# Gathering the first four experts' rows with the selection as weights, then transposing

**Profiler page.** How to read it: one execution, slowest core, us unless ns; L and a number is a source line. 1 busy time by engine, 2 the same in 40 slices (tenths; PEclk the granted TensorE clock), 3 DMA queues, 4 the chain that set the end, 5 groups by cost and what they waited for, 6 DMA issues and landing times. The chain is left out here.

```text
span 1497.9 us, 21301 instructions
## 1 busy us (share of the span) xinstructions
PE 1218.1 (81%) x9334; PEld 814.6 (54%) x9334; DVE 425.9 (28%) x975; ACT 294.1 (20%) x663; POOL 35.1 (2%) x42
## 2 busy tenths in 40 slices
PE   6999999997788777676769999998967757766755
PEld 6786758574455445343428875766544434433422
DVE  3677102342121121220214684125212202112122
ACT  3464102120011111100113551222101000100111
POOL 0210000000000000000000400000000000000000
PEclk9999999998899989987879999999989888888887
DMA  9434545369999999999996232873999999999995
GB/s 319 159 102 152 202 172 216 125 266 425 420 427 420 426 426 426 426 427 426 427 351 231 99 133 92 321 288 126 421 427 428 426 426 426 427 426 428 427 427 232
DMA packets 75147, 484.92 MB, mean 324 GB/s; under 512 B 15284, under 2 KB 21676, under 8 KB 48172
## 3 DMA queue, kind: packets, MB, share of 16 engines
q1 hardware_dynamic: 75052, 483.52, 79.4%
HBM read 481.41 MB, written 2.10 MB: 323 GB/s over the span
## 5 line engine op out<-in xcount | busy, mean ns | idle before, releaser
L1578 PE MATMUL ps<-ring,xnT 128*32 128x256 f32 x2688 | 325.3, 483 | 142.4 <-DMA ring<-in_moe_w 60.4
L1578 PEld LDWEIGHTS ps<-ring,xnT 128*32 128x32 f32 x2688 | 159.0, 134 | 244.8 <-issue 215.5
L1578 PE MATMUL ps<-arena,xnT 128*32 128x256 f32 x912 | 150.9, 497 | 50.6 <-DMA ring<-in_moe_w 47.3
L1070 PE MATMUL ps<-xnT,ring 128*128 128x256 f32 (+1 forms) x768 | 172.4, 384 | 1.5 <-ACT xnT L423 1.0
L1070 PEld LDWEIGHTS ps<-xnT,ring 128*128 128x128 f32 (+1 forms) x768 | 142.5, 188 | 29.1 <-issue 5.4
L1931 DVE SCALAR_TENSOR_TENSOR arena<-arena,ps 128x256 f32<-128x256 f32 x32 | 13.5, 422 | 483.7 <-ACT arena L1877 483.7
L1877 ACT ACTIVATE arena<-ps 128x256 f32<-128x256 f32 x32 | 12.3, 384 | 588.1 <-PE ps L1578 588.1
L1596 PEld LDWEIGHTS ps<-arena,xn 128*128 128x128 f32 x448 | 109.3, 335 | 10.8 <-issue 10.5
L1596 PE MATMUL ps<-arena,xn 128*128 128x128 f32 x448 | 113.3, 406 | 0.0
L1578 PEld LDWEIGHTS ps<-arena,xnT 128*32 128x32 f32 x912 | 67.9, 136 | 80.3 <-issue 74.5
L1945 DVE COPY arena<-ps 32x256 f32<-32x256 f32 x128 | 54.3, 424 | 170.5 <-PE ps L1585 169.7
(11 more groups left out here) (286 smaller groups left out, 1255.8 us busy)
## 6 DMA issues: line engine op xcount, KB each, us to landing
ring<-in_moe_w SPq DMA_DIRECT2D x122, 2048.0 KB, 31.2
arena<-in_moe_w SPq DMA_DIRECT2D x46, 2048.0 KB, 33.7
const<-in_moe_w SPq DMA_DIRECT2D x11, 2048.0 KB, 33.9
ring<-in_w_in SPq DMA_DIRECT2D x10, 2048.0 KB, 8.6
arena<-in_moe_w SPq DMA_DIRECT2D x13, 1024.0 KB, 24.1
const<-in_moe_w SPq DMA_DIRECT2D x13, 1024.0 KB, 26.3
ring<-in_ca_wkv SPq DMA_DIRECT2D x6, 2048.0 KB, 12.5
ring<-in_w_out SPq DMA_DIRECT2D x4, 2048.0 KB, 8.4
```

Source lines behind the costliest of these rows:

```text
L1070: ins = pe.matmul(ps[0:m, 4 + n % 2, b * T:(b + 1) * T], w[:, k, c0 + b * P:c0 + b * P + m], xnT[:, k, :], start=(k == 0), stop=(k == NK - 1))
L1578: ins = pe.matmul(out, lhs(e, k), half_of(s, k, fh), start=(k == 0), stop=(k == NK - 1))
```

**Timings so far.**

- median of three runs: 1499.59 us (1494.42, 1499.76 the others)
- profiled execution: 1499.69 us, span 1497.9 us
- mean granted TensorE clock: 0.915
- PE busy (matmuls): 1218.1 us, 81%
- DVE busy (VectorE): 425.9 us, 28%
- ACT busy (ScalarE): 294.1 us, 20%
- HBM over the span: 323 GB/s

**Task.**

```python
group_p = softmax(xt @ wg + bg); gp, gi = top_k(group_p, 1)
e_logits = (xt @ we + be) of the chosen group
ep, ei = top_k(softmax(e_logits), 2)
gates = gp * ep / sum(ep)
...
xb = xt[buf_tok].reshape(n_blocks, MOE_BLOCK, d)      # the rows of each expert
hid = silu(xblk @ w1[eid]) * (xblk @ w3[eid])
yb  = hid @ w2[eid]                                   # then scattered back by gate
```

**Patch.** The selection becomes the weights and the normalised rows the moving operand, in passes of 512 contiguous columns. The result then has the slots on the partitions, so it is copied from PSUM to SBUF (half by ScalarE, half by VectorE, into `ysb`), turned by eight transposes into banks 3 and 1, and evacuated with the gain as before. In VectorE's program the copy stands right after the second selection and the evacuation keeps its place behind the overflow table. The first expert waits for both evacuations.

```diff
@@ router_act
         act.wait_ge(*past("gather", 1))
-        gather_evac_act(act, FIRST_ROWS[0], 0, 0).then_inc(S["gather_act"], 1)
-    FIRST_ROWS = (0, 5)
+        act.activation(ysb[:, 0:512], ps[:, FIRST_ROWS[0], :], ACT.Copy).then_inc(S["gather_act"], 1)
+        act.wait_ge(*past("gather", 3))
+        gather_evac_act(act, FIRST_TURNED[0], 0, 0).then_inc(S["gather_act"], 1)
+    FIRST_ROWS, FIRST_TURNED = (0, 5), (3, 1)
@@ router_vec
         select(1)
 
+        vec.wait_ge(*past("gather", 2))
+        vec.tensor_copy(ysb[:, 512:], ps[:, FIRST_ROWS[1], :]).then_inc(S["gather_vec"], 1)
         vec.wait_ge(*past("rank_mm", 3))
...
         vec.tensor_copy(ov_int[:, 0:1], ov_table[:, NE - 1:NE]).then_inc(S["ov_known"], 1)
-        vec.wait_ge(*past("gather", 2))
-        vec.tensor_tensor(stage[:, 0, 4:8, :], gathered(FIRST_ROWS[1]),
+        vec.wait_ge(*past("gather", 4))
+        vec.tensor_tensor(stage[:, 0, 4:8, :], gathered(FIRST_TURNED[1]),
                           gains[:, 3, 4:8].unsqueeze(2).to_broadcast([P, 4, P]), ALU.mult).then_inc(S["gather_vec"], 1)
@@ gather_tile
-        for k in range(4):
-            ins = pe.matmul(gathered(FIRST_ROWS[half])[:, k, :], xn[:, tt, 4 * half + k::NK], sel[:, tt, :],
-                            start=(tt == 0 and k == 0), stop=(tt == NT - 1 and k == 3))
+        ins = pe.matmul(ps[:, FIRST_ROWS[half], :], sel[:, tt, :], xn[:, tt, half * 512:(half + 1) * 512],
+                        start=(tt == 0), stop=(tt == NT - 1))
@@ router_pe
         for half in range(2):
             gather_tile(pe, 1, half)
+        pe.wait_ge(*past("gather_act", 1))
+        pe.wait_ge(*past("gather_vec", 1))
+        for half in range(2):
+            for k in range(4):
+                ins = pe.transpose(gathered(FIRST_TURNED[half])[:, k, :], ysb[:, 4 * half + k::NK], ident)
+            ins.then_inc(S["gather"], 1)
@@ experts_pe
-            pe.wait_ge(*past("gather_act", 1))
-            pe.wait_ge(*past("gather_vec", 1))
+            pe.wait_ge(*past("gather_act", 2))
+            pe.wait_ge(*past("gather_vec", 2))
```

More of the change, by code:

```diff
@@ L194 @@
              logits_sb=(1, 1), group_exp=(1, 1), gate_exp=(2, 2), rank_mm=(3, 3), routed=(2, 2), ov_start=(2, 2),
-             x_turn=(8, 8), x_chosen=(8, 8), wge_scaled=(1, 1), sel=(2, 2), gather=(2, 2), gather_act=(1, 1),
-             gather_vec=(1, 1), act_step=(1, 1), vec_step=(77, 77), x_w1=(16, 16), x_w3=(16, 16), x_tanh=(16, 16),
+             x_turn=(8, 8), x_chosen=(8, 8), wge_scaled=(1, 1), sel=(2, 2), gather=(4, 4), gather_act=(2, 2),
+             gather_vec=(2, 2), act_step=(1, 1), vec_step=(77, 77), x_w1=(16, 16), x_w3=(16, 16), x_tanh=(16, 16),
              x_gated=(16, 16), x_h=(16, 16), x_hT=(16, 16), x_hTsb=(16, 16), x_y=(32, 32), x_yact=(32, 32),
```

**Outcome.** The edit hardly moved the run time (+0.29%).

| | before | changed |
|---|---|---|
| median of 13 runs | 1498.68 us | 1501.72 us |
| lowest and highest | 1494.42, 1500.04 | 1500.82, 1503.55 |
| ratio, 95% interval | | 1.0029 [1.0021, 1.0038] |
| profiled execution, span | 1499.69 us, 1497.9 us | 1501.72 us, 1500.0 us |
| mean granted TensorE clock | 0.915 | 0.909 |

The ratio times 1498.7 is 4.3 us; the medians are 3.0 us apart, the profiled spans 2.1 us.

The account below looks back on a forecast made before the run. Once the experts start, transfers bound the kernel, restarting when the first expert matmuls free a slot, so the router stage counts in full. Layer 1 +2.5 and layer 0 +0.2 gave +2.7 us: 1502.3 us, range 1497 to 1506.

Parts of the forecast that it names:

- The path: Router, gather, evacuation, first expert matmul: a microsecond there is a microsecond at the end.
- The order of VectorE: Layer 1 after the selection: gather, copy, overflow table, evacuation in series, 6.6 us against 5.1 before, +1.5.
- The first tile's gather: Layer 1, ahead of the last logits: shortens by about 1 us, of which 0.8 is gained.
- Layer 0: PE's key matmuls hold the gather back, the selection comes earlier, and the sum is +0.2 us.
- The clock in layer 1: At granted clock 0.54, wide matmuls +1.7 us, slow first experts about 1.8; either may not come, so +2.5 for the layer.
- The total: Both layers together +2.7 us, or 0.2%, giving 1502.3 us; within 0.5% given 0.93.
- The strongest way to slower: Clock at 0.54 through gather, transposes and first pairs, both layers: 3.5 us more in each, 1507.5 us; slower given 0.05.

**Why the prediction was right, and what it had wrong in size.**

The slowdown has two causes of about the same size, and taking away either one ends it. The times below are those of whole runs, or of the stage from the last loads that the attention output frees to the first slot that an expert frees, in one profiled execution. The first products are the first expert matmuls, up to that slot. Fillers are unused matmuls of 512 columns into a free PSUM bank, put where TensorE was idle.

The first cause is VectorE's program order. The new copy, which has to wait for the gather, stands ahead of the overflow table, so 3.1 us of table work that used to run under the gather now stand between the gather and the experts. The transposes hide a part of it: the first expert starts 1.72 us later in layer 0 and 0.90 in layer 1 than with the copy behind the table. With the copy put behind the table the kernel took 1496.69 us, a ratio of 0.9991 to before where the changed kernel has 1.0029. With only that order imposed on the kernel before, by one added wait, it took 1506.42 us, a ratio of 1.0074.

The second cause is TensorE's low clock in layer 1, which the narrow gather did not feel. The wide gather took 3.78 us at a granted clock of 0.50 where it took 1.98 at 1.00, and the first products 5.74 us where they had taken 3.97. With the order left as it is and six fillers in layer 1 the kernel took 1497.93 us, a ratio of 1.0002. With fillers and the better order it took 1495.96 us, a ratio of 0.9988, and layer 1's stage 19.53 us against 19.76 before.

By the stages of the profiles, the wide gather with the copy behind the table made layer 0 3.45 us shorter than before and layer 1, at the low clock, 3.56 us longer. The late table then added 3.28 us in layer 0 and 0.56 in layer 1. The sum is the 3.95 us by which the changed kernel's stages are longer.

- **The path.** The prediction said that a microsecond in the router stage is one at the end, since the weight stream starts again only when the first experts free a slot. Right: the profiled stages grew by 3.95 us, and the ratio of the times is worth 4.3 us.
- **The order of VectorE.** It said that copy, table and evacuation would follow the gather in series. Right: the table ran from 1041.16 to the evacuation at 1044.29, 3.13 us, against 3.2 forecast. The Trainium skill, "TensorE: Matmul & The Clock Gate", section "Architectural detail: the array is 16× 32×32, not 1× 128×128", states that VectorE's queue is strictly first in, first out. By that the table cannot pass the waiting copy; the trace agrees, as VectorE stood idle for 3.87 us with the table's work behind it.
- **The first tile's gather.** Expected to give back 0.8 us by letting the last logits start earlier. Measured: the second selection of layer 1 ended 9.74 us after the last attention loads instead of 10.71, so 0.97.
- **Layer 0.** Expected +0.2 for the stage, measured -0.17. The clock was 1.00 up to the experts. TensorE is busy there with the next layer's key matmuls, and since the first tile's gather ahead of them is shorter, the second one began 1.90 us earlier, 11.87 us after the last attention loads instead of 13.77. It then took 1.92 us up to VectorE's copy, where the narrow one had taken 3.91 up to its evacuation. The two savings, 3.89 us, pay for the 3.72 us that copy, late table and evacuation add.
- **The clock in layer 1: the term that was too small.** The prediction put 1.7 us on a wide gather at the low level and 1.8 on the first expert products, and then took only about half of the two, because both might come or not: +2.5 us for the layer. Both came in the profiled execution. The gather took 1.80 us more than at the full level, the first products 1.77 us more than before, and the layer cost 4.12 us. With 0.7 + 1.7 + 1.8 the full sum of its own terms would have been 4.2.
- **The total.** The forecast was +2.7 us; the medians are 3.0 us apart, but the stages 3.95 and the ratio 4.3. That 1502.3 us came within 0.6 us of the measured 1501.72 is in part luck: the forecast stood on a median of 1499.59 us for the kernel before, which over 13 runs was 1498.68.
- **The strongest way to slower,** the low clock in both layers at 1507.5 us, did not come, since layer 0's gather and transposes ran at 1.00. Its first products took 5.53 us, as before. The 1.8 us that this rival put on them could not come on top: they were already slow in the kernel before.

The order also acts through the clock in layer 0. In the changed kernel TensorE stands idle for 2.54 us ahead of the first expert, the clock falls to 0.50 as the experts begin, and the first products take 5.53 us. With the copy behind the table the wait is 0.83 us, the clock stays at 1.00, and they take 3.97. With two fillers in that wait in layer 0 and one in layer 1, the experts started no earlier, but the first products took 3.97 and 4.07 us instead of 5.53 and 5.74, and the kernel took 1498.81 us, a ratio of 1.0013. In layer 1 the late table is not what brought the low clock: it was at 0.50 before the second tile's gather began, in the kernel before too, and with the copy behind the table the first products still took 6.08 us. In the kernel before, the clock was back at 1.00 when the experts of layer 1 started; why it came back there and not after the wide gather was not shown.

Taking the table off the path gave 5.7 us by the ratios, known to about 2 us, and 3.84 by the stages: 2.62 from the earlier starts, 1.56 from layer 0's first products, less 0.34 in layer 1's. The two figures agree within that interval.

**What to carry to other kernels.**

When an engine's program gets a new wait, look at what stands behind it in that engine's order: independent work that used to fill the wait goes ahead of it, or it moves onto the path. Price wide matmuls at the clock that the trace grants at that place, not at the full one, and count the idle time that a change opens ahead of a dense matmul stage, as the next stage may pay for it as well. In this kernel the narrow gather, whose weight loads were busy for 3.90 of its 4.19 us, hid a low clock that the wide one paid for in full.

**What the runs showed that was not expected.**

- The narrow gather took 4.19 us at a granted clock of 0.50 and 4.08 at 1.00, the wide one 3.78 and 1.98. A profile of the narrow form does not show what the low level would cost the wide one.
- Fillers did not hold the clock reliably. With the same three and one unused matmuls of 512 columns ahead of layer 1's wide gather, it took 1.98 us in one profile and 3.66 in another. The two kernels differ up to there only in where VectorE copies in layer 0, and TensorE had done the same work at the same spacing for the 9 us before. The Trainium skill, "TensorE: Matmul & The Clock Gate", section "What's actually happening", states that how many matmuls of one kernel run at the low level changes from run to run. No run here shows that for one and the same kernel; these two profiles fit it.
- A long wait ahead of the experts is not the only way in which they came to start at the low level. In layer 0 of the kernel before, TensorE was busy for 3.74 of 4.5 us with the narrow gather and waited only 0.83 us, and the clock fell to 0.50 right after the experts had begun (first products 5.53 us). In the changed kernel with its copy behind the table the wait was the same 0.83 us, and the clock stayed at 1.00 (3.97 us). What makes the difference was not shown.
